# Attention stage: 32 weight tiles as three products of rounded parts in place of f32 products

## What was changed

The 32 strips become products of three rounded parts, as the first 24 slots already are. A new generator `split_strip` takes the place of `strip(8, 8, H)` and its like. ScalarE rounds each slot into one of two buffers XH (`strip_high`), which lie in the text half of X; VectorE writes the low part (`strip_low`) over the slot itself in the ring, under a second name RL with type fp32r. The input's parts now lie in H (HR, the name that region has later on), and the normed input itself in a place in the arena (HP). So the texts `ctx` and `pos` are loaded later, both by GpSimd: ctx when the last strip is done, pos when the ffn's first product is done. Each strip_high and strip_low stands at a fixed place in the program of its engine. Waits on `tables_loaded` are renumbered.

```diff
+        with nc.sbuf_tensor("ring_low", [P, RING, SLOT], F32R) as t:
+            RL = t[:, :, :]
...
+        with nc.sbuf_tensor("strip_high", [P, KD_, 2 * S], F32R) as t:
+            XH = [t[:, :, S + P * b:S + P * b + P] for b in range(2)]
...
+        HP = A(18432, KD_, S)
...
-            pool.wait_ge(sem("inputs_loaded"), 32)
-            pool.dma_start(H[:, :, S:2 * S], io["pos"]).then_inc(sem("tables_loaded"), 16)
-            pool.wait_ge(sem("tables_loaded"), 16)
...
+            pool.wait_ge(sem("lin_ready"), QT_ + STRIPS)
+            pool.dma_start(X[:, :, S:2 * S], io["ctx"]).then_inc(sem("tables_loaded"), 16)
...
+            pool.wait_ge(sem("tables_loaded"), 80)
+            pool.wait_ge(sem("lin_ready"), UP_DONE)
+            pool.dma_start(H[:, :, S:2 * S], io["pos"]).then_inc(sem("tables_loaded"), 16)
...
-            load(X[:, :, S:2 * S], io["ctx"])
...
-                linear(PLAIN, 8, H, S, part=lambda k: L.take("normed"))
+                linear(PLAIN, 8, HP, S, part=lambda k: L.take("normed"))
...
+            def split_strip(tiles, first):
+                w0, l0 = L.slots, L.lin
+                L.lin += tiles
+                L.slots += tiles
+                pe.wait_ge(sem("lin_free"), l0)
+                for t in range(tiles):
+                    if t >= 2:
+                        pe.wait_ge(sem("lin_free"), l0 + t - 1)
+                    pe.wait_ge(sem("parts_low"), QT_ - PLAIN + 1 + first + t + 1)
+                    for k in range(KD_):
+                        high = XH[(first + t) % 2][:, k, :]
+                        for w, x in ((high, 0), (high, 1), (RL[:, (w0 + t) % RING, P * k:P * k + P], 0)):
+                            ins = mm(bank(t % 2)[:, 0:S], w, HR[:, k, x, :], start=(k == 0 and w is high and not x),
+                                     stop=(k == 7 and w is not high))
+                            if k == 0 and w is high and not x:
+                                ins.then_inc(sem("slot_begun"), 1)
+                        if k == 7:
+                            ins.then_inc(sem("lin_ready"), 1)
+                        yield
...
-            misc = strip(8, 8, H)
+            misc = split_strip(8, 0)
...
-            gates = strip(8, 8, H)
+            gates = split_strip(8, 8)
...
-            gb = strip(16, 8, H)
+            gb = split_strip(16, 16)
...
-                copy(UPI[:, :, 0, :], H[:, :, 0:S]).then_inc(sem("parts_high"), 1)
+                copy(HR[:, :, 0, :], HP).then_inc(sem("parts_high"), 1)
...
+            def strip_high(i):
+                w = QT_ + i
+                act.wait_ge(sem(f"slot_loaded{w % RING}"), 16 * (w // RING + 1))
+                if i >= 2:
+                    act.wait_ge(sem("lin_ready"), w - 1)
+                copy(XH[i % 2], ring[:, w % RING, :].rearrange("p (k m) -> p k m", k=KD_)).then_inc(sem("parts_high"), 1)
...
+                elif t in (QT_ - 2, QT_ - 1):
+                    strip_high(t + 2 - QT_)
...
-            act.wait_ge(sem("inputs_loaded"), 64)
+            act.wait_ge(sem("inputs_loaded"), 48)
+            strip_high(2)
...
             L.give(f(HV, HV, ACT.Sqrt), "head_rstd")
+            strip_high(3)
...
             L.give(f(TSUM[0:8, 0:1], col("a_log")[0:8, :], ACT.Exp), "softplus_parts")
+            strip_high(4)
+            strip_high(5)
...
             L.give(f(ROWS[:, 3, :], ROWS[:, 3, :], ACT.Exp), "row_exps")
+            strip_high(6)
+            strip_high(7)
...
             L.give(copy(BETA, PS(1024, 8, S)), "beta_evacuated")
+            strip_high(8)
+            strip_high(9)
...
             L.give(copy(EDB, PS(2048, 8, P)), "exps_evacuated")
+            strip_high(10)
...
                 one(lambda ps: f(GT[:, t, :], ps[:, 0:S], ACT.Silu))
+                if t:
+                    strip_high(10 + t)
...
                 one(lambda ps: f(GB[:, t, :], ps[:, 0:S], ACT.Sigmoid))
+                if 18 + t < STRIPS:
+                    strip_high(18 + t)
...
-                    L.mark(stt(H[:, k, 0:S], X[:, k, 0:S], col(name, k), R2[:, 0:S], ALU.mult, ALU.mult), "normed")
+                    L.mark(stt(HP[:, k, :], X[:, k, 0:S], col(name, k), R2[:, 0:S], ALU.mult, ALU.mult), "normed")
...
-                tt(UPI[:, :, 1, :], H[:, :, 0:S], UPI[:, :, 0, :].bitcast(F32), ALU.subtract)\
+                tt(HR[:, :, 1, :], HP, HR[:, :, 0, :].bitcast(F32), ALU.subtract)\
...
+            def strip_low(*tiles):
+                for i in tiles:
+                    dve.wait_ge(sem("parts_high"), QT_ - PLAIN + 1 + i + 1)
+                    s = (QT_ + i) % RING
+                    tt(RL[:, s, :].rearrange("p (k m) -> p k m", k=KD_),
+                       ring[:, s, :].rearrange("p (k m) -> p k m", k=KD_), XH[i % 2].bitcast(F32),
+                       ALU.subtract).then_inc(sem("parts_low"), 1)
...
-            for t in range(3):
-                misc(t)
+            misc(0)
+            strip_low(2)
+            misc(1)
+            strip_low(3)
+            misc(2)
...
             L.give(stt(Q_, Q_, float(P) ** -0.5, PS(1024, 8, S), ALU.mult, ALU.mult), "heads_scaled")
+            strip_low(4)
             misc(3)
+            strip_low(5)
...
-            for t in range(4, 7):
-                misc(t)
+            strip_low(6)
+            misc(4)
+            misc(5)
+            strip_low(7)
+            misc(6)
+            strip_low(8)
...
             misc(7)
+            strip_low(9)
...
             L.give(ins, "decay_args")
+            strip_low(10)
...
             L.give(tt(KBG, KBG, EGB, ALU.mult), "gdn_operands")
+            strip_low(11)
...
             L.do(tt(dec, dec, over(col1("causal"), 16, 1), ALU.mult))
+            strip_low(12)
             L.give(norm(CKV, col("kv_norm", 0, 2), CKV, 2, 1.0 / 256), "latent_normed")
+            strip_low(13)
...
             L.give(tt(LT, PS(1024, 16, P), BETA.rearrange("p h (c i) -> p (h c) i", c=2), ALU.mult), "kk_evacuated")
+            strip_low(14)
...
             levels = col1("levels", LEVELS, P)
+            strip_low(15)
...
             L.give(tt(AT, PS(1024, 16, P), dec, ALU.mult), "kk_evacuated")
+            strip_low(16)
             L.give(tt(ML[1], LT, over(levels[:, 1, :], 16, 1), ALU.mult), "level_masked")
+            strip_low(17)
...
             L.give(cp(TI, PS(1024, 16, P)), "lower_updated")
+            strip_low(18)
...
                     L.give(tt(ML[(lev + 1) % 2], LT, over(levels[:, lev + 1, :], 16, 1), ALU.mult), "level_masked")
+                    if lev in (2, 4):
+                        strip_low(18 + lev // 2)
...
                 L.give(tt(halves(TT, 1, m), halves(TT, 1, m), compact(3072), ALU.subtract), "upper_updated")
+            strip_low(21)
...
             L.give(cp(VN0, PS(1024, 8, P)), "new_evacuated")
+            strip_low(22)
...
             L.do(cp(OG[:, :, 0:P], PS(3072, 8, P)))
+            strip_low(23)
...
                    "residual_ready")
+            strip_low(24)
...
             L.give(cp(VN1, PS(2048, 8, P)), "new_evacuated")
+            strip_low(25)
...
             L.give(cp(OG[:, :, P:S], PS(3072, 8, P)), "gdn_out")
+            strip_low(*range(26, STRIPS))
...
```

More of the change, by code:

```diff
@@ L42 @@
 EA_ACT = 6
+STRIPS = 32
+UP_DONE = QT_ + STRIPS + 16 + 8 + 8 + 16 + FT
 GATES_AHEAD = 3
@@ L165, in build @@
         with nc.sbuf_tensor("arena_below", [P, 18432], F32):
-            with nc.sbuf_tensor("up_input", [P, KD_, 2, S], F32R) as t:
-                UPI = t[:, :, :, :]
+            with nc.sbuf_tensor("plain_input", [P, 2, KD_, S], F32):
                 with nc.sbuf_tensor("up_rows", [P, 3, 2, SLOT], F32R) as r:
@@ L447, in _ @@
                 if b == 1:
-                    pool.wait_ge(sem("tables_loaded"), 80)
+                    pool.wait_ge(sem("tables_loaded"), 96)
                     pool.wait_ge(sem("inputs_scaled"), KD_)
@@ L694, in parted @@
                         for w, x in ((0, 0), (0, 1), (1, 0)):
-                            last = mm(bank(t % 2)[:, 0:S], UPR[:, t % 3, w, P * k:P * k + P], UPI[:, k, x, :],
+                            last = mm(bank(t % 2)[:, 0:S], UPR[:, t % 3, w, P * k:P * k + P], HR[:, k, x, :],
                                       start=(k == 0 and w == 0 and x == 0), stop=(k == 7 and w == 1))
@@ L703, in _ @@
             parted(QT_, 0)
-            pe.wait_ge(sem("inputs_loaded"), 64)
+            pe.wait_ge(sem("inputs_loaded"), 48)
             def strip(tiles, kt, rhs):
@@ L972, in _ @@
             sum_part(SQX, 7)
-            parted(FT, QT_ - PLAIN + 1)
+            parted(FT, QT_ - PLAIN + 1 + STRIPS)
+            assert L.lin == UP_DONE, L.lin
             L.take("ffn_inner")
@@ L1291, in column_sums @@
                 L.take("v_turned_evacuated")
-                pe.wait_ge(sem("tables_loaded"), 96)
+                pe.wait_ge(sem("tables_loaded"), 112)
                 for m in range(2):
@@ L1377, in _ @@
             sum_part(SQC, 7, b=5)
-            pe.wait_ge(sem("tables_loaded"), 112)
```

(9 more changed lines are left out.)

## What the kernel has to compute

```
h = rmsnorm(x, norm_mix_g)
z = h @ w_in                         # split into 9 parts
qkv_a, gate_a, a_a, b_a, c_q, c_kv, k_pe, gate_br_a, gate_br_b = split_in(z)
o_a = gdn_chunked(q_a, k_a, v_a, g_log, beta)      # chunked gated delta rule, 8 heads
o_a = rmsnorm(o_a, gdn_norm_g) * silu(gate_a)
... latent attention (c_q, c_kv, k_pe) -> o_b
merged = sigmoid(gate_br_a) * (o_a @ w_o_gdn) + sigmoid(gate_br_b) * (o_b @ w_o_mla)
x = x + merged @ w_out
h = rmsnorm(x, norm_ffn_g); u = conv(h @ w_up); x = x + (silu(gate) * up) @ w_down
```

## Baseline

| | |
|---|---|
| time, median of 3 runs | 3970.04 us (3969.2 to 3972.03) |
| profiled execution, its own time | 3978.84 us |
| its span, first to last instruction | 3977.0 us |
| PE busy | 3841.2 us, 97% of the span |
| DVE busy | 2844.1 us, 72% |
| ACT busy | 1583.6 us, 40% |
| mean granted clock of TensorE | 0.979 |

### One profiled run, no edit

One profiled execution on the slowest core, in us unless ns is written; L12 is line 12 of the kernel. 1 busy time (PEld: TensorE's weight loads), 2 busy tenths in 40 slices (PEclk: granted clock), 3 DMA queues, 4 the chain that ended last, 5 costly groups with the idle time before them and its releaser, 6 DMA issues.

```text
span 3977.0 us, 61252 instructions
## 1 busy us (share of the span) xinstructions
PE 3841.2 (97%) x21282; PEld 3189.7 (80%) x21282; DVE 2844.1 (72%) x5169; ACT 1583.6 (40%) x2433; POOL 88.1 (2%) x101
## 2 busy tenths in 40 slices
PE   8999999899989999999999999999979999999998
PEld 7897789544977888888888888888748888888887
DVE  6432266895788799999887777777563997777776
ACT  5201053231229444444484444444321094444443
POOL 0000000000000000000000000000400000000000
PEclk9899999999999999999999999999979999999999
DMA  5214555475434666666625666665764516666664
GB/s 193 85 43 127 159 181 158 137 237 183 143 122 128 192 196 194 190 194 190 188 72 180 190 190 187 188 189 189 182 232 159 165 58 196 190 189 187 189 189 143
DMA packets 203773, 666.53 MB, mean 168 GB/s; under 512 B 35920, under 2 KB 46176, under 8 KB 202480
## 3 DMA queue, kind: packets, MB, share of 16 engines
q1 hardware_dynamic: 166816, 602.71, 48.6%
q0 software_dynamic: 12496, 52.53, 4.3%
q10 hardware_dynamic: 24320, 9.37, 0.9%
HBM read 637.34 MB, written 26.15 MB: 167 GB/s over the span
## 4 chain that ended last, share of the span: by engine, by line
PE 88%; DVE 9%; ACT 1%; DMA 1%; issue 1%; DVEq 0%; SPq 0%; ACTq 0%; POOLq 0%
PE psum L1083 27%; PE psum L1069 17%; PE psum L1071 9%; PE psum L641 6%; PE psum L695 5%; PE psum L720 4%; PE psum L1160 4%; PE psum L1251 3%; PE psum L1149 2%; DVE arena L2353 1%; PE psum L1049 1%; DVE arena L2354 1%; PE psum L1128 1%; DVE arena L2355 1%; PE psum L1427 1%; PE psum L750 1%
## 5 line engine op out<-in xcount | busy, mean ns | idle before, releaser
L1083 PE MATMUL psum<-rows_split_odd,coef_split 128*128 128x512 f32 x2400 | 590.8, 396 | 4.5 <-DVE rows_split_odd L2497 3.6
L2502 DVE TENSOR_REDUCE work<-psum 128x256 f32<-128x512 f32 x360 | 248.9, 691 | 401.3 <-PE psum L1071 400.2
L1083 PE MATMUL psum<-rows_split,coef_split 128*128 128x512 f32 x2208 | 532.1, 390 | 0.3 <-issue 0.3
L1083 PEld LDWEIGHTS psum<-rows_split_odd,coef_split 128*128 128x128 f32 x2400 | 437.9, 188 | 106.5 <-issue 6.7
L1069 PE MATMUL psum<-input_split,rows_split 128*128 128x512 f32 x1440 | 513.9, 397 | 1.2 <-DVE rows_split L2497 1.2
L1069 PE MATMUL psum<-input_split,rows_split_odd 128*128 128x512 f32 x1440 | 510.0, 393 | 0.0
L1712 ACT ACTIVATE work<-work 128x256 f32<-128x256 f32 x360 | 150.7, 419 | 876.3 <-DVE work L2502 876.3
L1083 PEld LDWEIGHTS psum<-rows_split,coef_split 128*128 128x128 f32 x2208 | 402.0, 188 | 81.5 <-issue 0.9
L2497 DVE TENSOR_TENSOR rows_split_odd<-ring,rows_split_odd 128x1024 fp32r<-128x1024 f32 x380 | 462.1, 1217 | 5.9 <-ACT rows_split_odd L1514 5.9
L1514 ACT ACTIVATE rows_split_odd<-ring 128x1024 fp32r<-128x1024 f32 x380 | 400.6, 1055 | 156.3 <-PE psum L1083 154.9
L2497 DVE TENSOR_TENSOR rows_split<-ring,rows_split 128x1024 fp32r<-128x1024 f32 x364 | 442.7, 1216 | 5.3 <-ACT rows_split L1514 5.3
(11 more groups left out here) (446 smaller groups left out, 5293.0 us busy)
## 6 DMA issues: line engine op xcount, KB each, us to landing
ring<-in_u SPq DMA_DIRECT2D x384, 512.0 KB, 3.6
ring<-in_v SPq DMA_DIRECT2D x384, 512.0 KB, 3.5
ring<-in_w SPq DMA_DIRECT2D x372, 512.0 KB, 3.6
scratch_inj<-stage ACTq DMA_DIRECT2D x16, 512.0 KB, 5.5
arena<-scratch_inj POOLq DMA_DIRECT2D x7, 1024.0 KB, 7.6
scratch_cm<-work POOLq DMA_DIRECT2D x8, 512.0 KB, 5.9
scratch_cm<-arena POOLq DMA_DIRECT2D x8, 512.0 KB, 5.1
arena<-scratch_parked POOLq DMA_DIRECT2D x4, 1024.0 KB, 8.5
```

The source lines that it names most:

```text
L1083: last = mm(bank(2 + 2 * i + f), CFR[:, b, c, P * i:P * i + P], parts[:, v, 512 * f:512 * f + 512], start=(first and c == 0 and v == 0), s ...
L2502: dve.tensor_reduce(AC[:, b, :], bank(b).rearrange("p (x t) -> p t x", x=2), AX, ALU.add)\
```

## Expected

TensorE, busy 97% of the span, was taken as the bound. The terms -3.7 - 0.6 + 0 + 12.3 + 4 = +12.0 us, added to the median of 3970.04, gave 3982 us, with a range from 3971 to 3992.

## On the chip

Change in run time: +0.53%.

The changed kernel takes 3994.2 us (median of 4 runs, 3990.69 to 3997.78), the kernel before, measured beside it, 3969.62: a ratio of 1.0053 with an interval from 1.0036 to 1.0069, 14 to 27 us more (the two medians alone would give 1.0062). I had forecast 3982, slower by 12; the sign was right. The median lies 2 us above the end of my range; 1.0053 times the 3970.04 that the forecast starts from is 3991.1, 1 us inside it.

A forecast was written before the change was run, and what follows sets the result against it.

The forecast's parts named there:

- What a tile costs: All 32 strip tiles: 2.87 us each for 3.45, saving 18.6 us if TensorE alone set the pace.
- Rival 4: Strip products don't run as rounded ones: 5.18 us a tile, +55 us, 4025; chance 0.02.
- Part A: 101 to 154 us, to the q latent's row sum, 8 tiles: -3.7 us, clock unchanged.
- Part B: 154 to 209.8 us, up to the inverse's levels, 10 tiles: -0.6 us.
- Part C: 209.8 to 281 us, the inverse's six levels, 3 tiles in halves: subtractions hidden, 0 us.
- Part D: 281 to 331.5 us, recurrence and last six tiles, 11 tiles: waits for subtractions, +12.3 us, plus 4 for the clock.
- The clock's term: Tail from 281 us: half clock behind three of six new waits, +4 us, bounds 0 and 10.
- The moves: Later loads of ctx and pos, the ffn's parts at another address: 0 us.
- Rival 3: TensorE alone sets the pace, tile 22 starts right behind its products: 18.6 us saved, 3951.4; chance 0.05.
- Rival 1: Part D as worked out, but Part A's half clock no longer comes: 3969.5 to 3974; chance 0.15.
- Rival 2: Clock falls after nearly every wait, in Part B too: +20 us, 3990; chance 0.13.

The follow-up runs named there:

- e4: Changed kernel with all 32 strip tiles as f32 products again, new places and later loads of ctx and pos kept; ratio 0.9995 to the kernel before.
- e3: Changed kernel with unused f32 products filling TensorE's six waits ahead of tiles 21 to 26; ratio 1.0044 to the kernel before.
- e7: Changed kernel with tiles 0 to 20 as f32 products, only tiles 21 to 31 rounded; ratio 1.0055 to the kernel before.
- e9: Changed kernel with tiles 0 to 20 as f32 products and the subtractions of tiles 21 to 26 one step earlier; ratio 0.9986 to the kernel before.
- e2: Changed kernel with tiles 21 to 31 as f32 products, tiles 0 to 20 still rounded; ratio 1.0000 to the kernel before.
- e1: Changed kernel with the subtractions of tiles 21 to 26 one step earlier in VectorE's program; ratio 0.9993 to the kernel before.
- run 30: No separate run but a count: the unchanged kernel before, measured 30 times beside the experiments; median 3977.07 us.
- e8: e6 plus four unused f32 products on TensorE ahead of the q latent's row sum; ratio 0.9980 to the kernel before.
- e6: e1 plus tile 10's rounding moved behind the Exp and square, its subtraction two operations later; ratio 0.9984 to the kernel before.

## Looking back

### Why the prediction was right in direction and short in size

**What a tile costs: as worked out.** In the kernel after a tile's products are 0.12 us apart, three of them 0.36 (288.57 to 288.93 in TensorE's timeline), as in the earlier trace rows; eight of these are 2.88 us. The estimate of 2.59, made from the four passes that the Trainium skill states ("FP8 and Floating Point Precision", TensorE Precision Notes), did not come; the measurement decides. Rival 4, at 5.18 us a tile, falls by the 2.88.

**Part A: near, but with an open size.** -3.3 against -3.7 in the two profiles. The clock did not stay as I assumed: 0.79 for 0.84, by the working of the prediction (1 - 0.79) x 49.86 = 10.5 us of half clock for 8.5. By that working the clock took 2.0 back and the tiles gave some 5.3 (an estimate). How much of this repeats is open: over all profiled executions A takes 49.8 to 53.1 us in the four kernels whose first tiles are f32 (mean 52.3) and 46.9 to 51.5 in the six with rounded ones (mean 49.9). The half clock of A moves by as much as the change saves, or more: e4 has A at 49.80 without a single rounded tile.

**Part B: the step that failed.** I wrote that the chain "takes 12.9 us from 155.7 whatever tiles 8 and 9 take", and from that took 1.0 us off up to the kv latent's row sum. It was +4.26. What the sentence overlooked is in the traces twice. The chain begins on TensorE, with the row sum and the spreads, and these run at the granted clock: from the row sum to the end of the spreads' last product it is 6.7 us before (154.16 to 160.86) and 9.86 after (151.55 to 161.41), where the row sum and every spread run at half clock (0.63 us for a pair of products; before it is 0.38 up to 157.99 and 0.63 from there on). I had priced the spreads at 3.6 us, all at full clock; by the traces they took 4.9 before the change already (155.66 to 160.54) and 7.0 after (154.10 to 161.09). And ScalarE's rounding of tile 10 ties the Exp to the end of tile 8; that I had listed the roundings but looked only at the subtractions is the mistake. The rest of B, 40.48 us for 40.00, is +0.5 where I had +0.4 (+0.6 - 0.2), but not by its terms, so that this agreement is luck: TensorE waits 1.6 us in it, not the 3.35 with 1.05 of hops, and its granted clock is 0.92, which the sum left at 1.00. I had seen the wait ahead of the q latent's row sum grow, and priced it at its own length; the clock behind it was worth more (e3: 15.06 with the row sum at full clock, against 19.88).

The size of B's miss is not fixed. Up to tile 20 the f32 kernels here run one program (before without the moves), and the rounded ones another. In their profiled executions A and B take, in us:

| kernels | tiles 0 to 20 | A | B |
|---|---|---|---|
| before, e7, e9 | f32 | 53.13, 53.14, 53.14 | 55.62, 55.63, 55.62 |
| e4 | f32 | 49.80 | 55.62 |
| after, e2 | rounded | 49.86, 49.89 | 60.36, 60.37 |
| e1 | rounded | 46.86 | 56.51 |
| e3 | rounded | 51.29 | 54.88 |

On average B grows by 2.4 us, A shrinks by 2.8, and the two together stay within 0.5 us of what they were.

**Part C: near.** The subtractions in the levels stayed hidden, as worked out; the part is 0.9 us shorter, where I had 0.

**Part D: the waits as worked out, the clock under-sized.** Waits of 2.7 us, five times, and one of 3.92, before the tiles I had named; 12.2 us for 12.3. The clock's term was an estimate between 0 and 10, and I took 4, a fall behind three of the six; e3 makes it 7.4, with half clock behind four of them (tiles 21, 22, 23 and 26). This term, and B, are what the sum had too small. The rule of the Trainium skill ("TensorE: Matmul & The Clock Gate", HAM oscillation), that waits between bursts of matmuls bring the clock back to half, is told there of DMA waits of some 3 to 5 us. The trace agrees with it in that filled gaps gave 1.00 and open ones 0.88, and shows half clock behind waits of 2.7 us too; a fall in full behind each of the six did not come.

**The moves: nothing,** as e4 shows.

**The rivals.** Rival 3, the other side, fell at tile 22: it starts 2.67 us after its products, not right behind. Rival 1 wanted a clock in A that stays up; it went down. Rival 2, the clock in B too, gave the time that came closest, 3990, and for a reason that was half of the truth: the clock in D cost 7.4 of its 10, in B it fell right behind the longer wait in three of four executions of the same instructions (after, e1, e2; not in e3), and the order on ScalarE made that dearer. It had 0.13; the row of 4 us with only 1.15 busy, at 0.82 and 0.75 behind it, was the better guide to waits of 1.9 to 2.7 us than the row next to it.

By the ratio, the loss is 14 to 27 us, by the profile 18.3; that the medians are 24.6 apart is within what four runs of each can differ by. The kernel before, run 30 and 29 times beside the experiments, has medians of 3977.07 and 3976.08; the forecast's 3970.04 came from three runs and lies some 6 us under that. What is not settled is how often the half clock comes behind a wait of 1.94 us.

**A better version.** e8 takes 0.9980 [0.9966, 0.9994] of the time before the change, e6 0.9984, e9 0.9986: the change with its subtractions in another place is a gain of some 0.2%, at the edge of what these runs resolve, where as it stood it lost 0.5%. Of the three, e9 leaves a part of the sums out (its f32 tiles read the high part of the input alone), so it shows a time and is no kernel to use.

### What to carry to other kernels

Work that fills a wait is worth only as much as can start when the wait starts: if its preparation is written behind the very operation that it should cover, on an engine that takes its instructions in order, the wait is back at full length, however cheap the filler has become. So for each instruction that a change puts into an engine's queue, ask what stands before it there and what stands behind it, and write a producer one step ahead of the step that its consumer fills. And price a new wait of TensorE at more than its own length where the products behind it are on the chain: here 17.3 us of waits, which cost 12.2 after what the shorter tiles save, brought 7.4 us of half clock with them.

### What the runs showed of the hardware

The granted clock fell while TensorE had no gap at all. From 101.69 to 123.86 us of the kernel after it is busy 22.17 of 22.17 us; up to 114.37 the clock is 1.00. From 114.37 to 118.92, strip products right behind a set of spreads (8 of 128 rows), it is 0.63 at 4.55 of 4.55 us busy; from 118.92 to 123.86, the next set of spreads, it is 0.73 at 4.94 of 4.94. In D, 39 products whose result nobody reads kept the clock at 1.00 where the open gaps gave 0.88.
